# Expert weight chunks loaded as 16 KB runs per partition, in a decoder block with a 32-expert channel mixer

**Trace summary.** One profiled execution on the slowest core, in us unless ns is written; L12 is line 12 of the kernel. 1 busy time (PEld: TensorE's weight loads), 2 busy tenths in 40 slices (PEclk: granted clock), 3 DMA queues, 4 the chain that ended last, 5 costly groups with the idle time before them and its releaser, 6 DMA issues.

```text
span 1220.3 us, 13623 instructions
## 1 busy us (share of the span) xinstructions
PE 1165.7 (96%) x5385; PEld 507.9 (42%) x5385; DVE 354.3 (29%) x552; ACT 259.2 (21%) x450; POOL 38.4 (3%) x48
## 2 busy tenths in 40 slices
PE   7999999999999999999999999999999999999996
PEld 5887788863333333333333333333333333333332
DVE  4766655742111111122111222211111111111112
ACT  7556566431111111111111111111111111111110
POOL 1000230210000000000000000000000000000000
PEclk9999999979999999999999999999999999999999
DMA  8544336797999999999999999999999999999995
GB/s 315 207 172 173 138 138 220 280 405 286 410 416 417 418 417 417 417 417 417 418 417 418 417 417 418 418 417 417 418 417 417 418 417 417 417 417 417 418 417 240
DMA packets 89883, 447.58 MB, mean 367 GB/s; under 512 B 4774, under 2 KB 5316, under 8 KB 57060
## 3 DMA queue, kind: packets, MB, share of 16 engines
q1 hardware_dynamic: 89860, 447.26, 90.9%
HBM read 446.20 MB, written 1.05 MB: 367 GB/s over the span
## 4 chain that ended last, share of the span: by engine, by line
PE 74%; SPq 15%; DMA 5%; ACT 4%; DVE 1%; issue 1%; DVEq 0%
PE psum L976 28%; PE psum L793 16%; SPq L408 14%; PE psum L992 14%; DMA ring_b<-in_w_gate_up 5%; PE psum L1012 4%; PE psum L964 4%; PE psum L948 4%; ACT buffers L521 2%; PE psum L954 1%; PE psum L771 1%; PE psum L959 1%; ACT stage_r L521 1%; DVE stage_r L1199 0%; PE psum L940 0%
## 5 line engine op out<-in xcount | busy, mean ns | idle before, releaser
L976 PE MATMUL psum<-ring_b,buffers 128*64 128x512 f32 x1712 | 383.0, 596 | 6.9 <-DMA ring_b<-in_w_gate_up 6.4
L1419 DVE SCALAR_TENSOR_TENSOR x_sb<-psum,wgt,x_sb 128x1024 f32<-128x1024 f32 x64 | 82.1, 1283 | 547.0 <-PE psum L1012 547.0
L976 PEld LDWEIGHTS psum<-ring_b,buffers 128*64 128x64 f32 x1712 | 116.6, 137 | 266.7 <-issue 247.7
L793 PE MATMUL psum<-stage_r,model_r 128*128 128x512 f32 x672 | 162.5, 398 | 4.4 <-DVE stage_r L1199 2.4
L992 PE MATMUL psum<-ring_b,buffers 128*64 128x512 f32 x672 | 150.2, 594 | 7.4 <-ACT buffers L521 7.4
L793 PEld LDWEIGHTS psum<-stage_r,model_r 128*128 128x128 f32 x672 | 125.6, 190 | 32.9 <-issue 4.4
L715 ACT ACTIVATE buffers<-buffers 128x512 f32<-128x512 f32 x32 | 20.2, 630 | 553.0 <-DVE buffers L1411 553.0
L1199 DVE TENSOR_TENSOR stage_r<-ring_a,stage_r 128x1024 fp32r<-128x1024 f32 x72 | 90.3, 1274 | 49.1 <-ACT stage_r L521 49.1
L992 PE MATMUL psum<-ring_a,buffers 128*64 128x512 f32 x352 | 80.4, 598 | 16.9 <-ACT buffers L521 16.9
L992 PEld LDWEIGHTS psum<-ring_b,buffers 128*64 128x64 f32 x672 | 47.8, 137 | 99.6 <-issue 89.8
L521 ACT ACTIVATE stage_r<-ring_a 128x1024 fp32r<-128x1024 f32 x72 | 75.4, 1056 | 62.8 <-PE psum L793 56.4
(11 more groups left out here) (169 smaller groups left out, 551.4 us busy)
## 6 DMA issues: line engine op xcount, KB each, us to landing
ring_b<-in_w_gate_up SPq DMA_DIRECT2D x107, 2048.0 KB, 25.0
ring_b<-in_w_down SPq DMA_DIRECT2D x42, 2048.0 KB, 28.4
ring_a<-in_w_down SPq DMA_DIRECT2D x22, 2048.0 KB, 28.0
ring_a<-in_w_gate_up SPq DMA_DIRECT2D x21, 2048.0 KB, 23.0
ring_a<-in_w_in SPq DMA_DIRECT2D x11, 2048.0 KB, 8.0
ring_a<-in_w_mem_kv SPq DMA_DIRECT2D x2, 2048.0 KB, 7.5
ring_a<-in_w_br_sgu SPq DMA_DIRECT2D x1, 2048.0 KB, 7.7
ring_b<-in_w_out SPq DMA_DIRECT2D x1, 2048.0 KB, 8.6
```

Source lines behind the costliest of these rows:

```text
L793: last = mm(bank[:, 512 * t:512 * (t + 1)], lhsT[a][:, c0 + c, t * P:(t + 1) * P], stages[i % STAGES][b][:, c, :], start=(first and c == 0 ...
L976: last = mm(bank[SLOTS * half:SLOTS * (half + 1), :], xg[:, x_chunk(kc):x_chunk(kc) + SLOTS], w[:, c, col + 512 * half:col + 512 * (half + ...
L1419: v.scalar_tensor_tensor(x3[:, t, :], src, wgt[:, bass.ds(e + E * t, 1)], x3[:, t, :], ALU.mult, ALU.add).then_inc(summed, 1)
```

**Starting point.**

- time, median of 3 runs: 1223.77 us (1223.08 to 1226.0)
- the profiled execution: span 1220.3 us
- TensorE busy (page, part 1): 1165.7 us, 96%
- VectorE, ScalarE, GpSimd busy: 354.3, 259.2, 38.4 us
- DMA rate, most slices of the expert stage: 416 to 418 GB/s
- DMA packets: 89883, 447.58 MB; under 2 KB 5316, under 8 KB 57060
- issue to landing, gate_up and down into ring_b: 25.0 and 28.4 us
- h2 on GpSimd (timeline): four operations, 263.14 to 269.37 us; first gather at 271.21 us

**Computes.**

```python
x = x + moe_ffn(rms_norm(x, g_ffn), w_router, b_router, w_gate_up, b_gate_up, w_down, b_down)

def expert_block(args):           # one block of tokens, one expert
    tok, e = args
    xb = x_pad[tok]               # gathered rows, width D = 1024
    w1, b1 = w_gate_up[e], b_gate_up[e]      # 1024 x 2048
    w2, b2 = w_down[e], b_down[e]            # 1024 x 1024
    return swiglu_clamped(xb @ w1 + b1) @ w2 + b2

def swiglu_clamped(hh):
    glu, lin = jnp.split(hh, 2, axis=-1)
    glu = jnp.minimum(glu, 7.0)
    lin = jnp.clip(lin, -7.0, 7.0)
    return glu * jax.nn.sigmoid(1.702 * glu) * (lin + 1.0)
```

**Patch.** A chunk's contracted rows are dealt to the partitions in another order: within a block of 512 rows, partition p takes rows `4 p` to `4 p + 3`, which lie one behind the other in memory. A down chunk is then one run of 16 KB per partition (before, four of 4 KB), a gate_up chunk, which takes two of the four rows, one run of 16 KB (before, two of 8 KB) at a pitch of 32 KB. To match, the columns of `h2` and of `act_h` are written in the same order: the three kinds of operation that make them read in rows and store with a step of 128 elements. The shapes of the matmuls and the number of transfers stay.

```diff
@@
             return turn * (16 * TURN * PER_EXPERT // RING) + 16 * (before + m // RING + 1)
         def up_src(e, k):
-            return w_gate_up[0, e][k * 2 * P:(k + 1) * 2 * P, :].rearrange("(c p) n -> p c n", p=P)
+            half, c = k // 2, 2 * (k % 2)
+            rows_ = w_gate_up[0, e][half * 4 * P:(half + 1) * 4 * P, :].rearrange("(p c) n -> p c n", p=P)
+            return rows_[:, c:c + 2, :]
         def down_src(e, k):
-            return w_down[0, e][k * 4 * P:(k + 1) * 4 * P, :].rearrange("(c p) n -> p c n", p=P)
+            return w_down[0, e][k * 4 * P:(k + 1) * 4 * P, :].rearrange("(p c) n -> p (c n)", p=P)
+
+        def in_chunk(b, k):
+            return cube(buffer(b), 2) if k < UP_CHUNKS else buffer(b)
+
+        def by_rows(ap):
+            return ap.rearrange("q (p c) -> q p c", p=P)
+
+        def by_chunks(ap):
+            return ap.rearrange("q (c p) -> q p c", p=P)
         ALL_HEADS = HEADS + MHEADS
@@
             def expert_chunk(e, r, k):
                 b = expert_buffer(r, k)
-                src, c = (up_src(e, k), 2) if k < UP_CHUNKS else (down_src(e, k - UP_CHUNKS), 4)
-                sp.dma_start(cube(buffer(b), c), src).then_inc(ring_full[b], 16)
+                src = up_src(e, k) if k < UP_CHUNKS else down_src(e, k - UP_CHUNKS)
+                sp.dma_start(in_chunk(b, k), src).then_inc(ring_full[b], 16)
             def buffer_left(b):
                 if b <= FRONT_RING:
@@
                         sp.sem_inc(item_seen, 1)
                         oe = sp.value_load(over_e[0:1, 0:1], min_val=0, max_val=E - 1)
                         for k in range(UP_CHUNKS):
-                            sp.dma_start(cube(buffer(ORDER[k]), 2), up_src(oe, k)).then_inc(o_full, 16)
+                            sp.dma_start(in_chunk(ORDER[k], k), up_src(oe, k)).then_inc(o_full, 16)
                         for k in range(DOWN_CHUNKS):
-                            sp.dma_start(cube(buffer(ORDER[UP_CHUNKS + k]), 4), down_src(oe, k)).then_inc(o_full, 16)
+                            sp.dma_start(in_chunk(ORDER[UP_CHUNKS + k], UP_CHUNKS + k), down_src(oe, k)).then_inc(o_full, 16)
             sp.wait_ge(o_sum, n_over * NT + 1)
@@
             pool.wait_ge(x_rstd, 1)
             pool.wait_ge(bcast_in, 4 * 16)
             for t in range(NT):
-                nc.gpsimd.tensor_scalar(h2[:, t, 512:D], x3[:, t, 512:D],
+                nc.gpsimd.tensor_scalar(by_chunks(h2[:, t, 512:D]), by_rows(x3[:, t, 512:D]),
                                         rstd[:, SS_X2SUM + t:SS_X2SUM + t + 1], None, ALU.mult).then_inc(h2_scaled, 1)
                 pool.wait_ge(h2_scaled, t + 1)
-                nc.gpsimd.tensor_tensor(h2[:, t, 512:D], h2[:, t, 512:D], gffn_bc[:, 512:D],
-                                        ALU.mult).then_inc(h2_pool, 1)
+                nc.gpsimd.tensor_tensor(by_chunks(h2[:, t, 512:D]), by_chunks(h2[:, t, 512:D]),
+                                        by_rows(gffn_bc[:, 512:D]), ALU.mult).then_inc(h2_pool, 1)
         @block.scalar
@@
             link(last)
             v.tensor_tensor(sel3, ext2[:, :, 0:E], ext[:, :, 0:E], ALU.not_equal).then_inc(sel_done, 1)
             for t in range(NT):
-                last = v.scalar_tensor_tensor(h2[:, t, 0:512], x3[:, t, 0:512],
-                                              rstd[:, SS_X2SUM + t:SS_X2SUM + t + 1], gffn_bc[:, 0:512],
+                last = v.scalar_tensor_tensor(by_chunks(h2[:, t, 0:512]), by_rows(x3[:, t, 0:512]),
+                                              rstd[:, SS_X2SUM + t:SS_X2SUM + t + 1], by_rows(gffn_bc[:, 0:512]),
                                               ALU.mult, ALU.mult)
             last.then_inc(h2_done, 1)
             dve.wait_ge(rank_done, 1)
@@
                 step(v.tensor_scalar(ps_up, ps_up, -LIMIT, LIMIT, ALU.max, ALU.min), 1)
                 step(v.scalar_tensor_tensor(ps_up, ps_up, 1.0, glu, ALU.add, ALU.mult), 2)
                 dve.wait_ge(sig_done, e + 1)
-                v.tensor_tensor(act_h, ps_up, sig, ALU.mult).then_inc(h_done, 1)
+                v.tensor_tensor(by_chunks(act_h), by_rows(ps_up), by_rows(sig), ALU.mult).then_inc(h_done, 1)
             def sum_up(e, t, src=ps_add):
                 dve.wait_ge(scattered, e * NT + (NT + t + 1))
@@
                         step(v.scalar_tensor_tensor(ps_up, ps_up, 1.0, glu, ALU.add, ALU.mult))
                         assert count[0] == OLINKS
                         dve.wait_ge(o_sig, i + 1)
-                        v.tensor_tensor(act_h, ps_up, sig, ALU.mult).then_inc(o_h, 1)
+                        v.tensor_tensor(by_chunks(act_h), by_rows(ps_up), by_rows(sig), ALU.mult).then_inc(o_h, 1)
                         for t in range(NT):
                             dve.wait_ge(o_scat, i * NT + (t + 1))
                             v.scalar_tensor_tensor(x3[:, t, :], ps_add, over[:, 5 + t:6 + t], x3[:, t, :],
```

**Estimate beforehand.** The slower of TensorE and the weight loads was taken to bound the expert stage, the loads being slower. 1223.8 us less 7.7 us of waits plus 1.5 us for stores gave 1217.6 us, range 1214 to 1227.

**Outcome.** Run time went down by 0.59%.

| | before | after |
|---|---|---|
| time, median of 6 runs | 1224.26 us (1223.01 to 1227.84) | 1218.51 us (1216.16 to 1219.76) |
| ratio, 95% interval | | 0.9941 [0.9925, 0.9956] |
| span of the profiled execution | 1220.3 us | 1214.5 us |
| DMA packets | 89883 | 48923 |
| DMA rate, most slices of the expert stage | 416 to 418 GB/s | 426 to 430 GB/s |

The kernel became faster by 5.75 us by the medians, which is 0.47%, and by 5.8 us by the two profiled spans. The ratio on record isn't the quotient of the two medians; it gives 0.59%, and its interval, 0.44 to 0.75%, holds both. Lines of the kernel after stand 11 lines lower (L976 of before is L987, L992 is L1003, L1415 is L1426).

A forecast was written before the change was run, and what follows sets the result against it.

The forecast's parts named there:

- What bounded the kernel: Expert stage: TensorE needs 28.95 us an expert, loads 30.2 us at 417 GB/s; TensorE waits for chunks in last quarter.
- the cost of a packet: Weight loads: about 11 ns a packet, so 16 KB packets run near 430 GB/s, an expert's loads taking 29.2 us.
- The lead: Nine-chunk ring: loads about 27 us ahead; 0.3 us an expert eats 9 us over 31 experts, so all waits go.
- The rival: Expert loads: 16 KB runs at 32 KB pitch stream at 409 GB/s, about 1242 us; slower overall given 0.12.
- The cap of the gain: Last twenty experts: at TensorE's pace the last down product starts at 1197.0 instead of 1204.69, so at most 7.7 us.
- The stores: Stores stepping by 128 elements: act_h free except about 0.5 us at the last expert; h2 about 1 us before first gather.

**Why the prediction was right, and where its terms were off.**

The forecast was 1217.6 us (1214 to 1227), 6.2 us less than before; measured were 1218.51 us, 5.75 us less. The main cause is the one forecast: with 16 KB packets instead of 8 and 4 KB the weights arrive at 428 GB/s instead of 417, and TensorE no longer waits for them, which is 7.6 us in the profiles. That the sum came so near is in part luck, as the last point shows.

- What bounded the kernel. The forecast said that TensorE needs 28.95 us for an expert and its loads 30.2 us, so that the lead of the loads, which is what the ring of nine buffers holds ahead of TensorE, runs out and TensorE waits for chunks in the last quarter. This held; the waits lay in the last fifth, after 1000 us. After the change TensorE keeps its 28.95 us to the end and waits for no chunk, and the load queue waits 760 us for TensorE instead of 316.5.
- The main cause: the cost of a packet. The forecast read about 11 ns per packet from two short windows, which gave 430 GB/s and 29.2 us for an expert's loads; measured were 428 GB/s and, by the same division, 29.4 us. That two windows of 5 us came so near was partly luck: after the change, with all weight packets of one size, such windows still read 419 to 433 GB/s. With the changed order of addresses but 8 KB and 4 KB packets as before, the rate was 417 GB/s and the time 1225.49 us, ratio 1.0008 [0.9993, 1.0024]: packet size, not address order, made the gain. The size of the packet's cost follows from four mixes. An expert is 12.58 MB in 2048 packets before and 768 after, 1280 with the down chunks alone changed, 1536 with the gate_up chunks alone. At 417.5, 428, 423.5 and 422 GB/s (the middle of the slices or windows of each profile) that is 30.14, 29.40, 29.71 and 29.82 us. From the first to the second, 80 packets fewer on each of 16 engines save 0.74 us, 9.2 ns for a packet; with that, the other two come out at 29.70 and 29.84 us. The Trainium skill, DMA: Bandwidth & Descriptors, section Why small descriptors are slow (HBM only), puts a fixed overhead of about 3 cycles on each packet inside the DMA engine. At 850 MHz, the clock that the page's section Specifications gives for the fabric, this is an estimate of 3.5 ns, so the direction agrees and the 9.2 ns measured here decide.
- The lead. The forecast set the loads' shortfall (0.3 us an expert, 9 us in all) against a lead of 27 us and concluded that the waits would go entirely. They did; by the measured 29.4 us the shortfall was 0.45 us an expert, 14 us in all. The two halves of the change show how far the lead reaches. With the down chunks alone in 16 KB packets (423.5 GB/s) the kernel took 1216.07 us, with the gate_up chunks alone (422 GB/s) 1216.77 us. At 422 GB/s the loads fall 0.87 us an expert behind TensorE, 27 us in all, and there was still no wait for a chunk; that is all of the forecast's lead, so how much lower the rate might be isn't shown.
- The rival, that runs of 16 KB at a pitch of 32 KB stream slower (409 GB/s, 1242 us), didn't come: the gate_up chunks are such runs, and the rate was 428 GB/s.
- The cap of the gain, 7.7 us. The forecast took it from the last twenty experts of the kernel before. They took 579.08 us instead of 586.70, 7.6 us less, and that includes 0.34 us more for the last wait for `act_h`.
- The stores, which now step by 128 elements. The forecast let that of `act_h` take up to nearly twice its 0.69 us for nothing: it takes 1.03 to 1.07 us and no expert but the last pays, 0.34 us there (guessed: 0.5). The Trainium skill, Vector Engine (DVE) Microarchitecture Reference, section Measured stream behaviour on trn2, gives 1.71 ns a column for a destination that hops 4 KiB on every element against 1.05 for contiguous operands; for 512 columns that is an estimate of 0.34 us more. Here the hop is 512 bytes, and the trace agrees with 0.34 to 0.38 us more. For `h2` the forecast had about 1 us; the first gather started 0.44 us later.
- What it missed. The sum came out near by luck, because two errors offset: in the profiled executions the stores cost about 0.8 us instead of 1.5, but 1.4 us were lost where the last down products ran partly at a granted clock of 0.50, in 8.54 us instead of 7.11. No step of the forecast had that. With `h2` and `act_h` stored as before the kernel took 1217.87 us, and the down products still 8.81 us, though the wait ahead of them was back at 1.80 us as in the kernel before; so it isn't the slower stores' doing. What sets it is open, and whether the executions that weren't profiled lost it too isn't shown.

**What to carry to other kernels.**

When loads run beside the arithmetic, compare the two paces over one unit of work, and the lead that the ring holds against the difference times the units that are left: that says how much of the waiting a slightly faster load takes away. Here 1% more, 422 instead of 417.5 GB/s, took away all of it, so changing the down chunks alone did as well (1216.07 us), with no change to `h2`. A store with a large step can cost nothing where its engine has slack against TensorE, as for all experts here but the last; but look at the places with nothing to hide it: the first unit and the last.

**What the runs showed of the hardware.**

- Between 4 KB and 16 KB the size of a packet still matters when all 16 DMA engines are busy: each packet costs its engine 9.2 ns, which is 417 against 428 GB/s. The busy share doesn't tell: it reads 1.02 at 417 GB/s and 1.01 at 428.
- Reversing the rows' slots in the destination buffer is enough to break a 16 KB run into its rows: the same addresses gave 89883 packets instead of 48923.
- TensorE's clock fell from 1.00 to 0.50 (1.2 GHz) behind the last wait for the SwiGLU in all four profiles without waits for chunks (8.54 to 8.81 us for the last 32 down products) and in neither of the two with them (7.11 us). The gap doesn't tell them apart: it was 1.80 us in two of the four and in one of the two, and 2.14 us in the others. That is one profile of each kernel; what makes the difference wasn't tried.
- GpSimd's stores with a step of 128 elements took 1.52 us against 1.26 (two tensors in) and 2.07 against 1.62 (one tensor in); beside VectorE's stores of the same kind one took 2.84 us against 1.56, and 2.02 us in the kernel with the small packets, where less of it ran beside them. VectorE's masks beside GpSimd's last operation took 1.74 us against 0.48.
